# A float32r encoder layer on one core: order of the start, width of the router's weights, one semaphore target in the experts

## The edit

It has five parts.

1. Start: after the first strip, ScalarE and VectorE evict the first four turned memory blocks, then split the second strip, evict the other four, and split the third. Before, all three strips came first.
2. First tile of tokens: the first half of its rows is turned inside the last folding products (after `db == 0` of `j == 3`), the second half inside the first convolution product (before its third block of columns, by a new argument `amid`). Its evictions stand between the splits of the first strips.
3. Experts: the semaphore `freed` starts one higher, every target on it is one higher, except that of the first quarter (`f == 0`) of each expert, which keeps its number.
4. Router: the high and low parts of its weights lie side by side as 32 stationary columns, so that a block takes two matmuls. The low-part sums stand in rows 16 to 31, and the matmul that turns the logits adds them by a matrix `twice` instead of the identity.
5. The loops over tiles (one pass over two tiles, then two tiles by hand) are written out as four tiles.

```diff
@@ ScalarE
-                for g in range(AHEAD):
-                    strips.split_hi(act, 0, g)
+                strips.split_hi(act, 0, 0)
                 act.wait_ge(gain_loaded, STEP)
                 for k in range(KB):
+                    if k == 4:
+                        strips.split_hi(act, 0, 1)
                     act.wait_ge(filled, 1 + k // 4)
                     act.activation(act_hi[:, k, 0:MEM], bank(k // 4, k % 4)[:, 0:MEM], ACT.Copy,
                                    scale=gains[:, 2, k:k + 1]).then_inc(kv_hi, 1)
+                strips.split_hi(act, 0, 2)
...
                         act.activation(out_stage[n].rearrange("p (k c) -> p k c", k=4),
                                        bank((j + n + 1) % 2), ACT.Copy, scale=scale).then_inc(out_made, 1)
+                        if j == 3 and n == 0:
+                            act.wait_ge(consts_loaded, CONSTS * STEP)
+                            tile_hi(0, 0, 0)
+                            strips.split_hi(act, 0, CONV0 + 1)
...
-                for s in range(1, AHEAD):
-                    strips.split_hi(act, 0, CONV0 + s)
-                act.wait_ge(consts_loaded, 6 * STEP)
-                tile_hi(0, 0, 0)
                 tile_hi(0, 0, 1)
+                strips.split_hi(act, 0, CONV0 + 2)
@@ VectorE (the start and the first tile in the same order as ScalarE)
+                constants(dve.tensor_reduce(twice[:, :], ident[:, :].rearrange("p (m e) -> p e m", e=E), axis=X,
+                                            op=ALU.add))
@@ TensorE
+                        if j == 3 and db == 0:
+                            pe.wait_ge(xs_done, TB)
+                            pe.wait_ge(out_made, 7)
+                            turn_x(0)
...
-                pe.wait_ge(xs_done, TB)
-                pe.wait_ge(out_made, 7)
-                turn_x(0)
-                pe.wait_ge(out_made, 8)
-                turn_x(1)
...
+                            if amid is not None and kh == 0 and m == 2:
+                                amid()
...
+                        def turn_second():
+                            pe.wait_ge(out_made, 8)
+                            turn_x(1)
+                        columns(GROUP[f], i * NS, CONV0 + 2 * f, pairs[n], normed if f == 0 else None,
+                                turn_second if i == 0 and f == 0 else None)
...
-                        ins = product(pe, bank(g, 0)[0:E, :], (r_hi[:, k, :], r_lo[:, k, :]),
-                                      (q_hi[:, k, :], q_lo[:, k, :]), k == 0, k == KB - 1)
+                        pe.matmul(bank(g, 0)[0:2 * E, :], r_pair[:, k, :], q_hi[:, k, :], start=k == 0, stop=False)
+                        ins = pe.matmul(bank(g, 0)[0:E, :], r_pair[:, k, 0:E], q_lo[:, k, :], start=False,
+                                        stop=k == KB - 1)
...
-                        ins = pe.transpose(bank(1 - g, 0)[:, t * E:(t + 1) * E], logits_t[:, t * P:(t + 1) * P],
-                                           ident[0:E, 0:E])
+                        ins = pe.matmul(bank(1 - g, 0)[:, t * E:(t + 1) * E], logits_t[:, t * P:(t + 1) * P],
+                                        twice[0:2 * E, :], start=True, stop=True)
@@ the loops
-            with engine.Fori(0, TILES // 2 - 1) as j:
-                for n in range(2):
-                    tile(j * 2 + n, n, False)
-            tile(TILES - 2, 0, False)
-            tile(TILES - 1, 1, True)
+            for i in range(TILES):
+                tile(i, i % 2, i == TILES - 1)
@@ experts, VectorE
+                dve.sem_inc(freed, 1)
...
-                        dve.wait_ge(freed, e * NF + f + 3)
+                        dve.wait_ge(freed, e * NF + f + 4)
@@ experts, TensorE
-                        pe.wait_ge(freed, e * NF + f + 1)
+                        pe.wait_ge(freed, e * NF + f + (2 if f else 1))
...
-                        turn(1 - n, gathers, e * NF + 5)
+                        turn(1 - n, gathers, e * NF + 6)
```

More of the change, by code:

```diff
@@ L168, in build @@
     r_raw = sb("r_raw", [P, KB, E])
-    r_hi = sb("r_hi", [P, KB, E], F32R)
-    r_lo = sb("r_lo", [P, KB, E], F32R)
+    r_pair = sb("r_pair", [P, KB, 2 * E], F32R)
+    twice = sb("twice", [P, E])
     probs = sb("probs", [P, SEQ // P * E])
@@ L216, in front @@
         NS = 12
+        CONSTS = 6
         KV = 8
@@ L277, in front @@
             sem("probs_done"))
-        logits_t = junk[0:E, 0:2, :].rearrange("p t d -> p (t d)").bitcast(F32)
+        logits_t = junk[0:2 * E, 0:2, :].rearrange("p t d -> p (t d)").bitcast(F32)
         tiles = [b[:, :].rearrange("p (t d) -> p t d", t=TB) for b in (h, vin)]
@@ L297, in scores_bank, with each_tile @@
             return bank(half, t).rearrange("p (h m) -> p h m", m=MEM)
-        def tiles_loop(engine, tile):
-            with engine.Fori(0, TILES // 2 - 1) as j:
-                for n in range(2):
-                    tile(j * 2 + n, n, False)
-            tile(TILES - 2, 0, False)
-            tile(TILES - 1, 1, True)
+        def each_tile(tile):
+            for i in range(TILES):
+                tile(i, i % 2, i == TILES - 1)
         def rows(i):
@@ L341, in conv_tile @@
                             sp.dma_start(tiles[0], x_v[:, 0]).then_inc(at_x_loaded, STEP)
-                tiles_loop(sp, conv_tile)
+                each_tile(conv_tile)
                 for stored_out in out_stored:
@@ L362, in attend_tile @@
                                          ).then_inc(at_x_loaded, STEP)
-                tiles_loop(sp, attend_tile)
+                each_tile(attend_tile)
                 sp.wait_ge(probs_done, TILES)
@@ L413, in conv_tile @@
                     release(1)
-                tiles_loop(pool, conv_tile)
+                each_tile(conv_tile)
                 pool.wait_ge(v_done, 2 * TILES + 2)
@@ L438, in attend_tile @@
                         pool.sem_inc(r_free, 1)
-                tiles_loop(pool, attend_tile)
+                each_tile(attend_tile)
             @block.scalar
@@ L496, in _ @@
                         act.wait_ge(router_loaded, STEP)
-                        act.activation(r_hi[:, :, :], r_raw[:, :, :], ACT.Copy).then_inc(router_hi, 1)
+                        act.activation(r_pair[:, :, 0:E], r_raw[:, :, :], ACT.Copy).then_inc(router_hi, 1)
                         strips.split_hi(act, 0, KV)
@@ L555, in conv_tile @@
                         tile_hi(i + 1, 1 - n, 1)
-                tiles_loop(act, conv_tile)
+                each_tile(conv_tile)
                 def half_squares(n, half, count):
@@ L648, in attend_tile @@
                     act.wait_ge(routed, i + 1)
-                    act.activation(logits_t, bank(1 if last else 0, 0)[0:E, :], ACT.Copy).then_inc(logits_out, 1)
+                    act.activation(logits_t, bank(1 if last else 0, 0)[0:2 * E, :], ACT.Copy).then_inc(logits_out, 1)
                     if not last:
@@ L656, in attend_tile @@
                     act.activation(r_tmp, r_tmp, ACT.Exp).then_inc(r_exp, 1)
-                tiles_loop(act, attend_tile)
+                each_tile(attend_tile)
             @block.vector
@@ L674, in _ @@
                     dve.tensor_scalar(memx[:, t, :], memx[:, t, :], rstd[:, t:t + 1], None, ALU.mult).then_inc(mem_done, 1)
-                for g in range(AHEAD):
-                    strips.split_lo(dve, 0, g)
+                strips.split_lo(dve, 0, 0)
                 for k in range(KB):
+                    if k == 4:
+                        strips.split_lo(dve, 0, 1)
                     dve.wait_ge(kv_hi, k + 1)
@@ L681, in _ @@
                                              ALU.mult, ALU.subtract).then_inc(kv_lo, 1)
+                strips.split_lo(dve, 0, 2)
                 def tile_norm(i, chain):
@@ L722, in _ @@
                     strips.split_lo(dve, 0, KV + 2 * j + 2)
-                for s in range(1, AHEAD):
-                    strips.split_lo(dve, 0, CONV0 + s)
                 tile_lo(0, 0, 0)
+                strips.split_lo(dve, 0, CONV0 + 1)
                 tile_lo(0, 0, 1)
+                strips.split_lo(dve, 0, CONV0 + 2)
                 constants = Chain(dve, const_chain)
                 dve.wait_ge(router_hi, 1)
-                constants(dve.tensor_tensor(r_lo[:, :, :], r_raw[:, :, :], r_hi[:, :, :].bitcast(F32), ALU.subtract))
+                constants(dve.tensor_tensor(r_pair[:, :, E:2 * E], r_raw[:, :, :], r_pair[:, :, 0:E].bitcast(F32), ALU.subtract))
                 dve.wait_ge(consts_made, 6)
+                constants(dve.tensor_reduce(twice[:, :], ident[:, :].rearrange("p (m e) -> p e m", e=E), axis=X,
+                                            op=ALU.add))
                 constants(dve.tensor_reduce(own_digit[:, :], ident[:, :].rearrange("p (m a) -> p a m", a=P // E), axis=X,
@@ L802, in conv_tile @@
                     assert last or chain.n == PER, chain.n
-                tiles_loop(dve, conv_tile)
+                each_tile(conv_tile)
                 chain = Chain(dve, chain_sem, (TILES - 1) * PER + 6 + 12)
```

(38 more changed lines are left out.)

## The program it belongs to

```python
def short_conv_mixer(xn, w_in, conv_w, w_out):
    b_gate, c_gate, hx = jnp.split(xn @ w_in, 3, axis=-1)
    u = c_gate * hx
    up = jnp.pad(u, ((0, 0), (1, 1), (0, 0)))
    conv = up[:, :s] * conv_w[0] + up[:, 1:s + 1] * conv_w[1] + up[:, 2:] * conv_w[2]
    return (b_gate * conv) @ w_out

def memory_cross_attention(xn, memn, w_q, w_kv, w_o):
    q = (xn @ w_q).reshape(b, s, XATTN_HEADS, XATTN_HEAD_DIM)
    kv = (memn @ w_kv).reshape(b, m, 2, XATTN_HEADS, XATTN_HEAD_DIM)
    ...
    return o @ w_o                       # o = softmax(q k / 16) v, by heads

def expert_choice_moe(xn, router, w_gate, w_up, w_down):
    probs = jax.nn.softmax((xn @ router).astype(jnp.float32), axis=-1)
    aff, idx = lax.top_k(jnp.swapaxes(probs, 1, 2), cap)        # cap = 256
    xe = xn[bidx, idx]
    hid = jax.nn.silu(xe @ w_gate) * (xe @ w_up)                # per expert
    ye = (hid @ w_down) * aff[..., None]
    return jnp.zeros_like(xn).at[bidx, idx].add(ye)
```

## Baseline

| | before |
|---|---|
| median of 3 runs | 2514.43 us (2509.54 to 2515.15) |
| the profiled execution, its own time | 2512.2 us |
| its span | 2510.4 us |
| PE busy | 2366.8 us, 94% |
| PEld busy | 1997.8 us, 80% |
| DVE busy | 1352.6 us, 54% |
| ACT busy | 1022.2 us, 41% |
| DMA | 434.73 MB, 173 GB/s |
| chain that ended last | PE 85%, issue 5%, DVE 4%, ACT 3%, DMA 2% |
| mean granted clock of TensorE | 0.974 of full speed |

### Profiler output for the unedited kernel

One profiled execution on the slowest core, in us unless ns is written; L12 is line 12 of the kernel. 1 busy time (PEld: TensorE's weight loads), 2 busy tenths in 40 slices (PEclk: granted clock), 3 DMA queues, 4 the chain that ended last, 5 costly groups with the idle time before them and its releaser, 6 DMA issues.

```text
span 2510.4 us, 29595 instructions
## 1 busy us (share of the span) xinstructions
PE 2366.8 (94%) x11944; PEld 1997.8 (80%) x11945; DVE 1352.6 (54%) x1504; ACT 1022.2 (41%) x1188; POOL 201.4 (8%) x186
## 2 busy tenths in 40 slices
PE   7999999999989999999963999999999999999996
PEld 7978888888778878787842888888888888888875
DVE  5343444444335455545446566666666666656674
ACT  4432222312134344444321445454544545444553
POOL 0000000000000000000001011111111001111223
PEclk9999999999999999999975999999999999999998
DMA  7743434342422616333132476666666666666795
GB/s 250 263 166 102 151 101 149 104 150 84 168 101 81 238 51 225 104 124 134 35 124 90 148 224 216 215 217 217 217 204 205 211 216 217 217 217 217 246 349 175
DMA packets 266097, 434.73 MB, mean 173 GB/s; under 512 B 14832, under 2 KB 145904, under 8 KB 266016
## 3 DMA queue, kind: packets, MB, share of 16 engines
q1 hardware_dynamic: 235392, 345.56, 40.9%
q0 software_dynamic: 23200, 87.41, 10.8%
q10 hardware_dynamic: 7424, 0.61, 0.3%
HBM read 373.65 MB, written 59.90 MB: 173 GB/s over the span
## 4 chain that ended last, share of the span: by engine, by line
PE 85%; issue 5%; DVE 4%; ACT 3%; DMA 2%; POOL 1%; SPq 0%; DVEq 0%; POOLq 0%; ACTq 0%
PE ps L198 19%; PE ps L200 19%; PE ps L199 19%; PE ps L1764 17%; PE ps L1765 9%; ACT w_hi L85 1%; PE ps L1096 1%; PE ps L1749 1%; DMA xs<-residual 1%; DVE xs L1648 1%; DVE w_lo L90 1%; ACT junk L565 1%; DMA w_raw<-in_xattn_w_kv 0%; DVE vin L778 0%; ACT junk L1478 0%
## 5 line engine op out<-in xcount | busy, mean ns | idle before, releaser
L90 DVE TENSOR_TENSOR w_lo<-w_raw,w_hi 128x2048 fp32r<-128x2048 f32 x300 | 687.0, 2291 | 642.9 <-ACT w_hi L85 641.5
L85 ACT ACTIVATE w_hi<-w_raw 128x2048 fp32r<-128x2048 f32 x300 | 574.2, 1915 | 693.2 <-PE ps L200 595.6
L1764 PE MATMUL ps<-act_lo,w_hi 128*128 128x512 f32 x1024 | 358.8, 396 | 8.4 <-DVE w_lo L90 6.4
L1764 PE MATMUL ps<-act_hi,w_hi 128*128 128x512 f32 x1024 | 360.3, 398 | 5.4 <-DVE act_hi L1607 2.7
L198 PE MATMUL ps<-w_hi,q_hi 128*128 128x512 f32 x800 | 314.0, 392 | 5.9 <-DVE vin L1622 3.1
L200 PE MATMUL ps<-w_hi,q_lo 128*128 128x512 f32 x800 | 311.5, 389 | 0.0
L199 PE MATMUL ps<-w_lo,q_hi 128*128 128x512 f32 x800 | 311.3, 389 | 0.0
L1765 PE MATMUL ps<-act_hi,w_lo 128*128 128x256 f32 x1024 | 285.7, 279 | 0.0
L1765 PE MATMUL ps<-act_lo,w_lo 128*128 128x256 f32 x1024 | 285.2, 278 | 0.0
L1764 PEld LDWEIGHTS ps<-act_lo,w_hi 128*128 128x128 f32 x1024 | 193.2, 189 | 56.3 <-DVE w_lo L90 6.7
L1764 PEld LDWEIGHTS ps<-act_hi,w_hi 128*128 128x128 f32 x1024 | 193.3, 189 | 54.5 <-issue 7.3
(11 more groups left out here) (250 smaller groups left out, 3047.8 us busy)
## 6 DMA issues: line engine op xcount, KB each, us to landing
w_raw<-in_moe_w_gate SPq DMA_DIRECT2D x64, 1024.0 KB, 5.0
w_raw<-in_moe_w_up SPq DMA_DIRECT2D x64, 1024.0 KB, 5.0
w_raw<-in_moe_w_down SPq DMA_DIRECT2D x64, 1024.0 KB, 5.1
w_raw<-in_conv_w_in SPq DMA_DIRECT2D x48, 1024.0 KB, 5.1
w_raw<-in_conv_w_out SPq DMA_DIRECT2D x16, 1024.0 KB, 11.3
w_raw<-query_by_keys SPq DMA_DIRECT2D x16, 1024.0 KB, 6.3
w_raw<-values_by_output SPq DMA_DIRECT2D x16, 1024.0 KB, 5.0
h<-in_x SPq DMA_DIRECT2D x6, 2048.0 KB, 10.2
```

What stands on the lines that cost most here:

```text
L85: act.activation(self.hi[split], self.raw[raw], ACT.Copy).then_inc(self.hi_done, 1)
L90: dve.tensor_tensor(self.lo[split], self.raw[raw], self.hi[split].bitcast(F32), ALU.subtract).then_inc(self.lo_vector, 1)
L1764: pe.matmul(o, hi[:, k, c], xt[n][:, k, :], start=k == 0, stop=False)
```

## Timing with the edit

New time over old: 0.9985, so close to no change.

| | before | after |
|---|---|---|
| median of 20 runs each | 2513.55 us | 2510.20 us |
| range | 2509.54 to 2516.53 | 2507.34 to 2512.12 |
| ratio | | 0.9985, 95% interval 0.9979 to 0.9992 |
| profiled execution: span | 2510.4 us | 2505.9 us |
| PE busy | 2366.8 us | 2370.3 us |

What follows compares the result with a forecast made beforehand. The prediction took TensorE, busy for 94% of the span, to bound the kernel and counted only idle stretches closed: 6 + 7 + 6.5 + 1 = 20.5 us, so 2494 us, between 2485 and 2504.

Steps and rivals of the forecast that it cites:

- Start: At the start, nearly all of TensorE's 6.2 us wait for the turned memory rows' low parts comes back, about 6 us.
- First tile: Before the convolution, the 5.1 us eviction wait goes, less about 0.6 us, and the clock should hold: about 7 us.
- Experts: Between experts, the next one's first matmul no longer waits on an eviction: about 0.45 us at 15 boundaries, 6.5 us.
- Router: Router drops 8 of 24 matmuls a tile, 1.8 us; nothing comes of it in three tiles, 1 us in the last.
- The strongest way to a slower time: Clock drops behind the shortened router, strips missing in the first 130 us; over 25 us together, near 2520 us; slower: 0.02.

## Review

### Why the prediction was wrong

The forecast was 2494 us, as a sum of four gains: 6 us from the start, 7 us from the first tile, 6.5 us from the experts and 1 us from the router. Measured were 2510.2 against 2513.55 us. The main cause of the measured outcome: only the first tile's part arrived, 7.7 us in the trace, and the other three, together, took back over half of it: a strip of weights came too late for the earlier start, the experts' matmuls ran at a slower pace behind the gapless entry, and TensorE's clock fell behind the shorter router. A kernel with the first tile's part alone (and the loops written out) ran at 0.9966 of the time of the kernel before, 8.5 us less, the whole change at 0.9985. The ratios below are all to the kernel before.

- **First tile: right.** The forecast said that turning the rows inside products removes the 5.1 us wait and keeps the clock up, less 0.6 us for a new wait. The trace shows 7.7 us, and the new wait is 0.6 us.
- **Start: failed at "nearly all of that back, about 6 us".** The step left out when the fourth strip of weights would be ready, and the clock. The first product does begin 5.6 us earlier, at 15.5 us, and the first strip's products, at full clock, take 5.8 us instead of 8.0. But TensorE is then through with the third strip at 33.0 us, where it had been at 40.9 us, and ScalarE does not split the fourth before 34 us: it is issuing three loads of convolution taps, which hold it for 16.8 us together (8.7, 5.0 and 3.1 us). TensorE waited 5.3 us for that strip and then ran it partly at half clock, 1.7 us longer than before; 0.7 us of the gain was left. The profile before had no wait at this place because TensorE came 2.2 us after the strip was ready. Even the 0.7 us is partly luck with the clock, which the term for the start left out: in the four kernels with this start and these loads on ScalarE the wait was 3.5 to 5.7 us and the last key and value product ended at 67.8 to 70.7 us, where it ended at 69.7 us before. With these loads issued by GpSimd the wait was gone, that product ended at 66.4 us and the kernel ran at 0.9967. The Trainium skill, DMA: Bandwidth & Descriptors, in its rules for kernel authors, says of spreading loads over the issuing engines that it brings no bandwidth and only saves the issuer's time; that is all that was wanted here, and the trace agrees with the saving, the strip's split moving from 34.1 to 26.1 us.
- **Experts: failed at "0.45 us at 15 boundaries".** The gap at a boundary did go, from 0.68 to 0.22 us (at 15 boundaries 0.45 us is 6.75 us, which the sum had as 6.5). What I took as fixed, the time of the 128 pairs of matmuls behind it, was not: 44.12 us became 44.86 us. So an expert takes 68.84 instead of 68.57 us, and from the second expert's start to the fifteenth's it is 894.8 us instead of 892.2. Three kernels with the gapless entry (the changed one, and this one with the router or the loads put right) ran at 0.3533 us a pair in all of their 42 experts from the second to the fifteenth. With only the old wait back, 13 of 14 ran at 0.3466 us, and the kernel at 0.9978, not clear of the whole change's 0.9985; with a wait for TensorE's own last product, 1 of 14, and the kernel at 1.0002. A wait thus costs 0.46 us and often, not always, buys 0.74 us. Why the pair has two paces stays open.
- **Router: failed at "in three tiles TensorE then only waits longer, so nothing comes of it".** It waits longer, and the clock falls. The idle time ahead of the turning of the next tile's rows grew from 2.1 to 3.2 us, the turning took 6.67, 5.35 and 6.34 us instead of 3.71, 3.71 and 5.22, and the lead shrank by 5.7 us over three tiles. Over eight kernels, all 12 such turnings behind the short router were slow (5.1 to 6.7 us), and 4 of 12 behind the long one (5.1 to 5.4 us). With the long router, three matmuls a block, back in these three tiles the kernel ran at 0.9964. The Trainium skill, TensorE: Matmul & The Clock Gate, Part 1, says that "the default state is throttled, and activity releases the throttle" and that the number of slow matmuls differs from run to run of one kernel. The trace agrees with the first: behind the 5.3 us wait the granted clock of 35 to 42 us was 0.51, and the products, 0.21 us apart at first, were 0.12 us apart from 42 us on. With one trace of each kernel no run here shows the second. The last tile's router and what stands around it gave 2.2 us instead of 1.
- **The strongest way to a slower time** named this clock drop, and strips missing in the first 130 us. Both came. They stood in the forecast only as a way to a slower time, with a chance of 2 per cent because together they would have to cost over 25 us. By what was measured (5.3 us of wait, 5.7 us at the router's seams) they deserved some 5 us each as terms of the sum, which alone would have put the forecast at 2504 us.

In the two profiles the lead over the kernel before is 0.7 us behind the start, 8.4 us behind the first tile, 8.2 us ahead of the three seams, 2.5 us behind them, 4.7 us at the first expert, 5.1 us at the second, 2.5 us at the fifteenth, and 4.5 us at the end. The stretch from the fifteenth expert to the end took between 162.4 and 165.9 us in the eight kernels' traces, so the last 2 us are not put down to the change.

With the old wait of the experts, the long router in three tiles and the loads issued by GpSimd, all at once, the kernel reached 0.9952, about 12 us under the one before. The parts do not simply add: 5 of 14 experts found the faster pace there, and 13 experts took 898.0 us, against 891.3 us with the old wait alone put back and 894.8 us in the changed kernel.

### What to carry to other kernels

When a wait is taken out early in a dense stage, work out anew when each later input is needed, and look at what its producer does in the meantime, loads that it issues included: a producer that was just in time is now late. Work taken from TensorE ahead of a wait that stays was no gain here, and it cost clock; leave it there, or put it where TensorE is the last to arrive. A small saving of entry time on a repeated block is worth reading over the whole block, since its steady pace can change with the entry: here 0.46 us saved came with 0.74 us lost.

### What the runs showed of the hardware

- A row of 512 and 256 column float32r matmuls with a weight load for each has two steady paces at full clock, 0.3466 and 0.3533 us a pair. From the second to the fourteenth expert of every trace the pace that a row began with was kept for all 128 pairs (44.12 or 44.13 us against 44.86, or 44.97 behind a gap); without a gap ahead it was the slower one in 42 of 42 experts. The Trainium skill, TensorE: Matmul & The Clock Gate, in the section "Wait — 56ns, not 53.3ns?", gives columns over 2.4 GHz plus about 2.5 ns from start to start of back-to-back matmuls; an estimate by it is 0.325 us a pair, under both paces measured, and the measurement decides.
- With idle pieces of 1.40 and 1.79 us ahead of the turning, the turning ran slow in 12 of 12 cases; with 0.77 and 1.27 to 1.29 us, in 4 of 12. At the first seam the granted clock of the 27 us around it was 0.87 with the longer pieces, after the change, and 1.00 with the shorter ones, before it.
- Three loads of 128 x 8 scattered elements of 4 bytes held ScalarE's sequencer for 8.7, 5.0 and 3.1 us, from 16.0 to 32.8 us without a break. Two loads of the same form just ahead of them took 0.37 and 0.60 us, and the three took 0.9 us each when GpSimd issued them from 5 us on, so the form alone does not explain it; what does is not shown.
